# Memory attention of half the tokens moved into the expert stage, in small steps

### Which function is being tuned?

```python
x = x + jnp.concatenate([ya, yb], axis=-1) @ w_out[l]
x = x + mem_xattn(rmsnorm(x, g_mem[l]), rmsnorm(mem, g_memkv[l]), w_mq[l], w_mkv[l], w_mo[l])
x = x + peer(rmsnorm(x, g_ffn[l]), w_pq[l], sub_keys[l], expert_u[l], expert_v[l])
...
def mem_xattn(h, mem_n, w_mq, w_mkv, w_mo):   # 4 heads of 256, 256 memory tokens
    logits = jnp.einsum('bshd,bmhd->bhsm', q, k).astype(jnp.float32) * (MEM_HEAD ** -0.5)
    probs = jax.nn.softmax(logits, axis=-1)
    o = jnp.einsum('bhsm,bmhd->bshd', probs.astype(v.dtype), v).reshape(B, S, D_MODEL)
    return o @ w_mo
def peer(h, w_pq, sub_keys, expert_u, expert_v):   # 8 heads, top 16 of 16,384 experts per token and head
    q = (t @ w_pq).reshape(T, PEER_HEADS, 2, PEER_HALF)
    s = jnp.einsum('thpd,hpkd->thpk', q, sub_keys).astype(jnp.float32)
    sv, si = lax.top_k(s, PEER_TOPK)
    ...
        u = expert_u[ib]
        hid = jax.nn.gelu(jnp.einsum('td,thkd->thk', tb, u).astype(jnp.float32), approximate=False) * gb
        return jnp.einsum('thk,thkd->td', hid.astype(tb.dtype), expert_v[ib])
```

### What does the change do?

The tokens are cut in two halves of 256. The memory block handles tokens 0 to 255 only; the attention outputs y of the other half are written to DRAM. The expert block now makes 16 units of the first half and then 16 of the second. Within the first 16 units, two small steps a batch carry the second half through the w_out product, the norm, memory attention and w_mo, as plain float32 matmuls on unsplit slabs. For this the slabs of w_out, w_mq and w_mo are loaded a second time, and y, x, the memory keys and values and the gains are read in the expert block. The query weights w_pq are loaded once per head and half, where before they were loaded once per head. PSUM holds one expert accumulator (two banks) where it held two, and three banks serve the late steps. The routing of the first unit of the second half is fitted in at units 14 and 15.

```diff
-        self.x1 = at(b[2], NT, D)
-        self.mT = [rounded("mT_hi", 1792, KD, T), rounded("mT_lo", b[4], KD, T)]
+        self.x1 = at(b[2], NA, D)
+        self.mT = [rounded("mT_hi", 1792, KD, TA), rounded("mT_lo", b[4], KD, TA)]
...
+        late.x1 = self.x2[1]
+        late.km = at(3840, KD, NMEM)
+        late.slab = [at(f2 + 2048 * i, 2048) for i in range(2)]
+        late.xn = at(b[3], NA, D)
+        late.qmT = at(b[3], KD, TA)
+        late.yT = at(b[7], KD, TA)
+        late.mT = late.yT
+        late.oT = late.yT
+        late.square = at(b[12], D)
+        late.pmT = [at(b[12] + 512 * i, 2, TA) for i in range(2)]
+        late.gain = at(b[13], D)
+        late.vm = at(c, 2, D)
+        late.pm = [at(c + 2048 + 512 * i, NA, NMEM) for i in range(2)]
+        late.htok = at(3840, NA, D)
...
     def turned_bank(t):
 
-        return (4 + 2 * t) % 8
+        return 4 + 2 * t
 
     with nc.Block() as block:
         @block.sync
         def _(sp):
-            sp.dma_start(m.x1, dram["x"].rearrange("(t p) d -> p t d", p=P)).then_inc(S["x1_in"], 16)
+            sp.dma_start(m.x1, dram["x"][0:TA, :].rearrange("(t p) d -> p t d", p=P)).then_inc(S["x1_in"], 16)
             sp.dma_start(m.gm, dram["g_mem"].to_broadcast([P, D])).then_inc(S["x1_in"], 16)
             load_slabs(sp, S, slabs, S_WO + NSLAB, S_MQ + NSLAB)
+            sp.dma_start(dram["y_spill"].rearrange("p (a b) -> p a b", b=TA), m.yT[:, :, TA:T]).then_inc(S["y_out"], 16)
...
-                    for t in range(NT):
+                    for t in range(NA):
                         for k in range(4):
...
                 for k in range(KD):
-                    last = split_matmul(pe, ps[:, 4 + n % 2, :], [v[:, k, P * (n % 2):P * (n % 2 + 1)] for v in w],
+                    last = split_matmul(pe, ps[:, 4 + n % 2, 0:TA], [v[:, k, P * (n % 2):P * (n % 2 + 1)] for v in w],
                                         [v[:, k, :] for v in m.mT], k == 0, k == KD - 1)
...
 AHEAD = 2
-UNITS = PH * NT
+VISITS = 2 * PH
+UNITS = NA * VISITS
 GATHERS = 2
 BATCHES = TOPK // GATHERS
 HALF = TOPK // 2
+TURNOVER = UNITS // 2 - AHEAD
+LATE_BANK = 5
...
+def late_steps():
+
+    rest = [("rest", 0)]
+    some = lambda name, first, last: [(name, i) for i in range(first, last)]
+    norm = lambda r, out: (rest + some("square", 2 * r, 2 * r + 2) + 2 * rest + some("var", r, r + 1)
+                           + some("root", r, r + 1) + 2 * rest + some(out, 0, 2) + rest)
+    steps = 8 * rest + some("wo", 0, 32) + norm(0, "xn") + some("mT", 0, 4) + 2 * rest + some("mq", 0, 32)
+    steps += some("keys", 0, 4) + rest + some("probs", 0, 1) + rest + some("turn", 0, 1) + some("probs", 1, 2)
+    steps += 2 * rest + some("vals", 0, 2) + some("turn", 1, 2) + rest + some("keys", 4, 6) + some("vals", 2, 4)
+    steps += rest + some("keys", 6, 8) + some("probs", 2, 3) + rest + some("turn", 2, 3) + some("probs", 3, 4)
+    steps += 2 * rest + some("vals", 4, 6) + some("turn", 3, 4) + 3 * rest + some("vals", 6, 8) + 2 * rest
+    steps += some("mo", 0, 32) + norm(1, "htok") + some("tT", 0, 4)
+    assert len(steps) <= 2 * BATCHES * TURNOVER
+    return steps
+
+
+def tile_of(n):
+
+    return NA * (n // (UNITS // 2)) + n % NA
+
+
+def pieces(n, b):
+
+    if n == TURNOVER:
+        return [(n + 2, 0)] if b == BATCHES - 1 else []
+    if n == TURNOVER + 1:
+        return [(n + 1, b + 1)] if b < 3 else [(n + 2, b - 4)] if b > 3 else []
+    return [(n + AHEAD, b // 2)] if b % 2 == 1 and n + AHEAD < UNITS else []
+
+
+def settles(n, b):
+
+    if b == 0 and 0 < n < UNITS - 1 and n != TURNOVER + 1:
+        return [n + 1]
+    return [n + 1] if (n, b) == (TURNOVER + 1, 3) else []
+
+
+def query_parts(n, b):
+
+    if n in (TURNOVER, TURNOVER + 1):
+        v = PH + n - TURNOVER
+        return [(v, b // 2, range(4 * (b % 2), 4 * (b % 2) + 4))] if b < 4 else []
+    v = n // 2 + 2
+    if v >= VISITS or v == PH or v == PH + 1:
+        return []
+    if n % 2 == 0:
+        return [(v, 0, range(b, b + 1))]
+    return [(v, 1, range(2 * b, 2 * b + 2))] if b < 4 else []
+
+
+def query_of(n):
+
+    if n in (TURNOVER, TURNOVER + 1):
+        return PH + n - TURNOVER
+    v = n // 2 + 2
+    return None if n % 2 == 0 or v >= VISITS or v == PH or v == PH + 1 else v
+
+
+def slab_loads(n, b):
+
+    if n in (TURNOVER, TURNOVER + 1):
+        return [(PH + 1 + n - TURNOVER, b // 2 - 1)] if b in (2, 4) else []
+    v = n // 2 + 3
+    if n % 2 == 0 or v >= VISITS or b not in (0, 4):
+        return []
+    if v == PH + 1:
+        return []
+    return [(v, b // 4)]
+
+
...
-    ACC, Q, QUAD, SC = 0, 4, 5, 6
+    ACC, Q, SC, QUAD = 0, 2, 3, 4
...
+            def late_slab(n):
+
+                if n >= 2:
+                    k = n - 2
+                    if k < 4:
+                        sp.wait_ge(S["m_wo_ps"], 2 * k + 2)
+                    elif k < 8:
+                        sp.wait_ge(S["m_mq_ps"], 2 * (k - 4) + 2)
+                    else:
+                        sp.wait_ge(S["m_mo_ps"], 2 * (k - 8) + 2)
+                src = dram[("w_out", "w_mq", "w_mo")[n // 4]]
+                sp.dma_start(late.slab[n % 2], src[:, 2048 * (n % 4):2048 * (n % 4 + 1)]).then_inc(S[f"m_slab{n % 2}"], 16)
...
+            def query_slab(v, p):
+
+                sp.wait_ge(S["q_ps"], 2 * (v - 1) + p + 1)
+                col = 2048 * (v % PH) + 1024 * p
+                sp.dma_start(m.pslab[p], dram["w_pq"][:, col:col + 1024]).then_inc(S[f"pq_in{p}"], 16)
...
+            for p in range(2):
+                query_slab(1, p)
+            sp.dma_start(both(late.yT), dram["y_spill"]).then_inc(S["m_y_in"], 16)
+            late_slab(0)
+            late_slab(1)
+            for t in range(NA):
+                sp.wait_ge(S[f"hrep{t}"], 16 * ROWS * ROWS)
+            sp.dma_start(late.x1, dram["x"][TA:T, :].rearrange("(t p) d -> p t d", p=P)).then_inc(S["m_x_in"], 16)
+            sp.dma_start(late.gain, dram["g_mem"].to_broadcast([P, D])).then_inc(S["m_gain"], 16)
+            for p in range(2):
+                query_slab(2, p)
+            sp.dma_start(both(late.km), dram["km_spill"]).then_inc(S["m_km_in"], 16)
+            sp.dma_start(both(late.vm), dram["vm_spill"]).then_inc(S["m_vm_in"], 16)
+            for n in range(UNITS):
+                if n > 0 and finishing(n - 1) is not None:
+                    store(finishing(n - 1))
+                for b in range(BATCHES):
+                    s = BATCHES * n + b
+                    for i in (2 * s, 2 * s + 1):
+                        if i < len(steps):
+                            load(*steps[i])
+                    for v, p in slab_loads(n, b):
+                        query_slab(v, p)
...
-                if b == 0 and n >= 2:
-                    pe.wait_ge(S["acc_free"], n - 1)
+                if b == 0 and n >= 1:
+                    pe.wait_ge(S["acc_free"], n)
...
+            def late_rows(i, src, first, sem, freed):
+
+                n, t, k = i // 8, i // 4 % 2, i % 4
+                half, ks = n // 2, n % 2
+                if t == 0 and k == 0:
+                    slab = first + n
+                    pe.wait_ge(S[f"m_slab{slab % 2}"], 16 * (slab // 2 + 1))
+                if n == 2 and t == 1 and k == 0:
+                    pe.wait_ge(S[freed], 1)
+                w = late.slab[(first + n) % 2].rearrange("p (k c) -> p k c", k=4)
+                last = pe.matmul(ps[:, late_bank(2 * half + t), :], src[:, 4 * ks + k, P * t:P * (t + 1)], w[:, k, :],
+                                 start=(ks == 0 and k == 0), stop=(ks == 1 and k == 3))
+                if k == 3:
+                    last.then_inc(S[sem], 1)
+
...
+                elif name == "mq":
+                    n, part = i // 4, i % 4
+                    if i == 0:
+                        pe.wait_ge(S["m_mT"], 4)
+                    if i % 8 == 0:
+                        slab = 4 + n // 2
+                        pe.wait_ge(S[f"m_slab{slab % 2}"], 16 * (slab // 2 + 1))
+                    if n >= 3 and part == 0:
+                        pe.wait_ge(S["m_qm"], n - 2)
+                    w = late.slab[n // 2 % 2].rearrange("p (k c) -> p k c", k=KD)
+                    for k in (2 * part, 2 * part + 1):
+                        last = pe.matmul(ps[:, late_bank(n), 0:TA], w[:, k, P * (n % 2):P * (n % 2 + 1)],
+                                         late.mT[:, k, :], start=(k == 0), stop=(k == KD - 1))
+                    if part == 3:
+                        last.then_inc(S["m_mq_ps"], 1)
+                elif name == "keys":
...
-                            key_scores(h + 1, t - 1)
+                    s = BATCHES * n + b
+                    for v, p, ks in query_parts(n, b):
+                        query(v, p, ks)
+                    if b == 5 and query_of(n) is not None:
+                        key_scores(query_of(n))
+                    for i in (2 * s, 2 * s + 1):
+                        if i < len(steps):
+                            step(*steps[i])
```

(150 more changed lines are left out.)

360 lines of the change are left out of this document (232 added, 128 removed).

### Where does the old version spend its time?

The page is one execution under the profiler, slowest core; times in us unless marked ns, Lnnn a source line. Parts: engine busy times, 40 slices in busy tenths (PEclk is TensorE's granted clock), DMA queues, the critical chain, the costliest instruction groups (busy, mean ns, idle before and its releaser), DMA issues.

```text
span 2063.0 us, 20597 instructions
## 1 busy us (share of the span) xinstructions
PE 1441.0 (70%) x7068; PEld 762.0 (37%) x7068; DVE 1271.6 (62%) x2770; ACT 575.2 (28%) x1384; POOL 878.2 (43%) x657
## 2 busy tenths in 40 slices
PE   7998868887898757677567566656666656765554
PEld 6776758775675622122112112212212212211110
DVE  2333954443223277777777777677777777777764
ACT  5336423332331122222222222222222222222222
POOL 4221522221331055555454545455555454555452
PEclk9999989898899878778788879788868878877766
DMA  5111410002411389999999999999999999999996
GB/s 204 62 62 51 153 43 1 2 2 74 161 62 41 84 354 420 421 421 421 419 420 404 421 419 408 421 405 421 416 404 415 420 414 421 405 421 405 422 410 278
DMA packets 85625, 598.53 MB, mean 290 GB/s; under 512 B 9840, under 2 KB 9840, under 8 KB 15504
## 3 DMA queue, kind: packets, MB, share of 16 engines
q0 software_dynamic: 73728, 536.90, 63.2%
q1 hardware_dynamic: 11792, 60.31, 8.4%
HBM read 588.79 MB, written 4.19 MB: 287 GB/s over the span
## 4 chain that ended last, share of the span: by engine, by line
DMA 38%; PE 10%; DVE 8%; POOL 4%; issue 3%; ACT 2%; DVEq 0%; POOLq 0%; ACTq 0%
DMA arena<-experts,arena 38%; PE ps L1518 9%; DVE arena L1705 5%; POOL arena L1460 4%; ACT arena L1593 2%; PE ps L1480 1%; ACT arena L1586 1%; DVEq L1615 0%; DVE arena L1644 0%; POOL arena L1466 0%; DVE arena L1646 0%; DVE arena L1647 0%; DVE arena L1620 0%; DVE arena L1622 0%; DVE arena L1619 0%
## 5 line engine op out<-in xcount | busy, mean ns | idle before, releaser
L1518 PE MATMUL ps<-arena 128*64 128x512 f32 x2048 | 683.1, 803 | 442.6 <-ACT arena L1593 442.2
L1460 POOL DMA_INDIRECT arena<-experts,arena x512 | 611.7, 1195 | 679.1 <-PE ps L1518 532.9
L1705 DVE CUSTOM_DVE_ANT_0 arena<-arena 128x1024 f32<-128x1024 f32 x512 | 650.5, 1282 | 295.6 <-DMA arena<-experts,arena 286.8
L1518 PEld LDWEIGHTS ps<-arena 128*64 128x64 f32 x2048 | 153.9, 168 | 863.1 <-ACT arena L1593 644.7
L1586 ACT ACTIVATE arena<-arena 128x2 f32<-128x2 f32 x256 | 52.1, 204 | 931.2 <-DVE arena L1705 931.2
L1480 PE MATMUL ps<-arena 128*128 128x256 f32 x512 | 156.9, 438 | 8.1 <-PEq L250 8.1
L1593 ACT ACTIVATE arena<-arena 128x64 f32<-128x64 f32 x512 | 150.2, 340 | 8.4
L1480 PEld LDWEIGHTS ps<-arena 128*128 128x128 f32 x512 | 98.1, 211 | 122.9 <-issue 112.3
L317 POOL TENSOR_TENSOR w_lo<-slab,w_hi_mem 128x2048 fp32r<-128x2048 f32 x11 | 50.3, 4579 | 173.6 <-ACT w_hi_mem L308 173.6
L963 POOL TENSOR_TENSOR arena<-arena 128x512 f32<-128x512 f32 x40 | 56.1, 1410 | 146.1 <-DVE arena L1033 123.9
L317 POOL TENSOR_TENSOR w_lo<-slab,w_hi_mix 128x2048 fp32r<-128x2048 f32 (+1 forms) x10 | 46.4, 4645 | 92.1 <-ACT w_hi_mix L308 92.0
(11 more groups left out here) (290 smaller groups left out, 2197.2 us busy)
## 6 DMA issues: line engine op xcount, KB each, us to landing
slab<-w_in SPq DMA_DIRECT2D x9, 1024.0 KB, 4.9
arena<-w_pq SPq DMA_DIRECT2D x16, 512.0 KB, 8.1
arena<-experts,arena POOLq DMA_INDIRECT x512, 12.5
slab<-w_mk SPq DMA_DIRECT2D x4, 1024.0 KB, 4.8
slab<-w_mv SPq DMA_DIRECT2D x4, 1024.0 KB, 4.8
slab<-w_out SPq DMA_DIRECT2D x4, 1024.0 KB, 4.8
slab<-w_mq SPq DMA_DIRECT2D x4, 1024.0 KB, 4.7
slab<-w_mo SPq DMA_DIRECT2D x4, 1024.0 KB, 4.8
```

Source lines behind the costliest of these rows:

```text
L1460: pool.indirect_dma_start(m.ring[g % slots], None, dram["experts"], bass.IndirectOffsetOnAxis(ap=m.idx[n % 2][:, c:c + 1], axis=0)).then_i ...
L1518: last = pe.matmul(ps[W * j:W * (j + 1), ACC + 2 * (n % 2) + half, :], m.spot[b % 2][:, i, :], m.ring[(TOPK * n + GATHERS * b + i) % slots ...
L1705: last = dve.tensor_tensor_reduce(u, u, m.hrep[t][c % ROWS], 1.0, 0.0, ALU.mult, ALU.add, m.dot[n % 2][:, c:c + 1])
```

### How fast was the old version?

| | us |
|---|---|
| median of 3 runs (lowest, highest) | 2059.27 (2058.13, 2061.8) |
| the profiled execution: its time, its span | 2064.83, 2063.0 |
| PE, DVE, ACT, POOL busy in the span | 1441.0, 1271.6, 575.2, 878.2 |
| share of the 16 DMA engines' span taken by the gathers' queue | 63.2% |

### Did it help?

Change in run time: -0.87%.

| us | before | after |
|---|---|---|
| median (lowest, highest), 5 runs each | 2059.27 (2056.57, 2061.8) | 2041.89 (2037.34, 2044.39) |
| span of the profiled execution | 2063.0 | 2038.8 |

The ratio is 0.9913, 95% interval 0.9897 to 0.993: 17 us faster. The accounting follows the traces, so it ends at 24.

What follows compares the result with a forecast made beforehand. The prediction took DMA to bound the expert block, and PE with its chain of small steps the memory block. Saving 72 us, less 53 for bytes and 8 for other costs, gave 11 us less: 2048 us, range 2012 to 2085.

Steps and rivals of the forecast that it cites:

- What bounds the expert block: Expert block, 745 to 2050 us: DMA share 1.00 at 414 GB/s, PE busy only 837 of 1305 us.
- Bytes on the path: Expert block: 28.8 MB added, about 7 MB moved before gathers fill the queues, the other 22 MB costing 53 us.
- Other costs in the expert block: Single accumulator, turnover at units 14 and 15 and second query load at the start: perhaps 8 us added.
- Products with w_out and w_mo: Memory block: half of 336 split matmuls go, 40 us saved, less 6 us for waits on the parts.
- Product with w_mq: Memory block: keeps its 192 matmuls with halved columns, so the weight load bounds them; 8 us saved.
- Attention, norms and the unsplit slab: Memory block: attention (40 us) loses about 18 us, the unsplit slab and the norms 12 us.
- The way to the other side: Expert block: late matmuls ahead of expert matmuls hold ring slots 0.4 us longer per batch, 35 us, giving 2083; slower 0.33.

### Why the direction was right and some terms were not

**The main cause.** The change trades time in which DMA idles against bytes in a block that DMA bounds. The memory block, with 256 tokens in place of 512, is 85.0 us shorter in the traces; with 3.0 us of scatter in the blocks ahead of it, the first gather goes 88.0 us earlier. The expert block gets 24.0 MB more to move, at about 408 GB/s, and lasts 63.8 us longer; 24.2 us are left in the profiled pair and 17.4 us between the medians. That bytes set the price was shown by taking them away: without ten of the late weight loads (10.4 MB) the kernel took 24.1 us less, and without sixteen loads of the query weights as well (8.4 MB more) another 22.6 us, at 407.7 to 408.0 GB/s in the expert block each time. That the added matmuls do not set it was shown too: with 104 of the 128 late product matmuls left out, PE was busy 42.6 us less and the time moved by 2.1 us, which is within the scatter. No kernel took the late steps of VectorE and ScalarE away; what the bytes leave for them and all else is 5.2 us.

**What bounds the expert block.** The prediction took DMA as the bound from a share of 1.00 at 414 GB/s against PE at 837 of 1305 us. Right, and the kernels with loads or matmuls left out confirm it. The Trainium skill, page "DMA: Bandwidth & Descriptors", section "Where 436 GB/s comes from", puts the limit of a core at about 358 GB/s for transfers between HBM and SBUF and at 435 GB/s for the ports of SBUF. Here loads from DRAM ran at 420 GB/s (84.05 MB from 860 to 1060 us in the kernel before), so the measurement is nearer to the second figure and decides. By the page's first figure the 24.0 MB would be an estimated 67 us; the added bytes cost 58.6 us by the rate before the change, and the block grew by 63.8.

**Bytes on the path.** Forecast: 28.8 MB added, 7 MB of it before the gathers fill the queues, 22 MB in 53 us. Measured: 24.0 MB more behind the first gather, 58.6 us of them, and 2.2 MB more ahead of it (54.77 against 52.54 MB), so 26.2 MB in all. The 28.8 MB also counted half of x and eight of the copies, 3.1 MB, which the kernel before moved as well, ahead of its first gather. The idea was right; the bytes on the path were put 2 MB too low and the rate at 414 GB/s instead of 409.5.

**Other costs in the expert block.** Forecast: 8 us for the single accumulator, the turnover of the routing and the second query load. Measured: 5.2 us beyond the bytes. The single accumulator by itself, put into the kernel before, cost 1.8 us with an interval from 0 to 4. The routing ahead of the first gather took 24.9 us as before (24.8), though a second query load now falls into it. A stretch from 1130 to 1160 us that moved 308 GB/s instead of 420 (which for 30 us leaves out 3.4 MB, or 8 us) is larger than the whole remainder, so elsewhere the rate was slightly better than counted. In it run the eight copies of the second half's normed tokens. The prediction priced them by their bytes at 414 GB/s, but in the kernel before such copies moved 240 GB/s at a full DMA share with nothing beside them. Their source in SBUF is not the reason, since with the same transfers taken from DRAM the dip and the time stayed (2042.73 us); the reason stays open.

**Products with w_out and w_mo.** Forecast: half of 336 split matmuls at 0.236 us are 40 us, less 6 us for waits on the slab parts, so 34. Measured: 29.3 us by the stretches (11.9 and 17.4). The rate per matmul held at 0.233 to 0.236 us. The waits on slab parts were smaller than feared, 1.28 us in each product. What the prediction did not name are the waits behind each product: 2.66 and 3.93 us in which TensorE idles until the first tile is normed, since with two tiles in place of four it has too little left to multiply meanwhile. Without them the two products saved 35.9 us, near the 34.

**Product with w_mq.** This term was mis-sized most: the prediction said that its weight loads, 0.193 us each in the rows, bound a matmul of 256 columns, and that only 8 us are saved. Measured: 19.7 us, at 0.129 us a matmul. The rows after show why the reading was wrong:

```profile
L354 PE MATMUL ps<-mT_hi,w_hi_mem 128*128 128x256 f32 x64 | 19.1, 298 | 7.3 <-DVE mT_lo L1365 6.2 <-POOL w_lo L347 1.2
L355 PEld LDWEIGHTS ps<-mT_lo,w_hi_mem 128*128 128x128 f32 x64 | 12.9, 202 | 0.0
```

A load still lasts 202 ns in its row, yet loads follow each other every 129 ns: they overlap. The mean duration of one record is no bound on the rate. Nor could the trace of the kernel before show the bound: there the matmuls of 512 columns set the distance between starts, 0.23 us, and a load of 0.19 us had ended before the next began. Starts that follow each other, in a stretch with shorter matmuls, give it. The Trainium skill, page "TensorE: Matmul & The Clock Gate", section "LDWEIGHTS (loading the stationary operand)", states columns / 1.2 in ns, an estimate of 107 ns for 128 columns; the 129 ns measured lie above it, and far below the row's 202.

**Attention, norms and the unsplit slab.** Forecast: 18 us for the attention; 16.8 measured. For the norms and the unsplit slab 12 us were put down, and 19.3 measured: 6.8 at the slab, 4.5 and 8.0 at the two norms. With the waits of 2.66 and 3.93 us for the first normed tile, which stand in the stretches of the products, the norms gave back less, and the three saved 12.7 us. The second norm shows it: with two tiles in place of four it took 8.8 us instead of 16.8, or 12.7 with the wait ahead of it, so only about a quarter of it goes with half of the tiles.

**The way to the other side.** The prediction feared 0.4 us per batch because late matmuls stand ahead of the expert matmuls in TensorE's order. It did not come: leaving most of them out moved the time by 2.1 us, within the scatter, where the fear would have given back 20 to 35 us. They fall into time in which TensorE else waits for ScalarE.

In sum the forecast of 72 - 53 - 8 = 11 us stands against 88.0 - 58.6 - 5.2 = 24.2 us in the traces. The savings of the memory block were put 13 us too low (72 against 85.0), nearly all of it at w_mq (8 against 19.7), and 3.0 us are scatter ahead of it. The costs came within 3 us (61 against 63.8), partly by luck: the bytes were priced 5.6 us too low and the rest 2.8 us too high.

### What carries over to other kernels?

When work is moved into a stage that DMA saturates, price it by the bytes that it loads again, at the rate of that stage, and set that against the time by which the stage starts earlier; compute in the gaps of the engines was nearly free here, as taking 42.6 of TensorE's 94.6 added us away moved the time by 2.1. The change paid because 85 us of the memory block were bought with 64 us, most of them traffic, and it would pay more with fewer repeated loads: sixteen loads of query weights and ten of slabs were 47 us. Take the rate of a pipelined instruction from the distance between its starts, not from its mean duration.

### What did the runs show of the hardware?

- Gathers of 8 KB rows and plain loads of 4 and 8 KB rows share the DMA engines at one common price: 407.7 to 409.5 GB/s over the expert block, whether the plain loads were 8.39, 13.56, 21.95 or 32.35 MB.
- A full DMA share does not say that a full amount moves: while eight copies of 256 KB to 64 partitions each, a gain spread over all partitions and query weights ran beside the gathers, the share was 1.02 at 308 GB/s, against 1.01 at 420 after it; with such copies alone it was 1.02 at 240 GB/s. A gain load alone beside the gathers left 419.
- Weight loads of 128 columns in the rounded format, shown as 0.19 to 0.20 us each, went through at one every 0.129 us.
- The mean granted clock, as a share of full speed, was 0.89 from 640 to 1100 us with PE busy 349 us, and 0.82 with PE busy 306 us; with DMA as the bound this changed nothing in the time.
